# SSD outputs: double-buffered weights, another order on VectorE, and loads signalled and ordered apart

## Chip, cores and metric

The kernel runs on one NeuronCore of a Trainium2 chip. The metric is the device time of one execution in microseconds (us); lower is better. A change is made to one of its stages, and the question is what that does to the time of the whole.

## What is computed

One layer of a hybrid backbone over 2048 latent tokens of width 1024 (plus 256 context tokens): an input projection, a bidirectional Mamba-2 SSD mixer beside a Hyena long convolution, a merge, an output projection and a final norm. The change lies in the part of the SSD mixer that makes its output, chunk by chunk (16 chunks of 128 tokens, 16 heads of 64, 4 groups with a state of 128, two directions):

```python
def ssd_chunked(xdt, a, bmat, cmat, init_state, with_output):
    ...
    seg = a_cs[:, :, :, None] - a_cs[:, :, None, :]
    decay = jnp.exp(jnp.where(lower_tri, seg, -jnp.inf))
    scores = jnp.einsum("bcqgn,bcsgn->bcqsg", cmat, bmat)
    y_diag = jnp.einsum("bcqsg,bcqsgr,bcsgrp->bcqgrp", scores, decay, xdt)
    y_off = jnp.einsum("bcqgn,bcgrpn,bcqgr->bcqgrp", cmat, start_states, jnp.exp(a_cs))
    y = (y_diag + y_off).reshape(bsz, seqlen, *xdt.shape[3:])
...
y_l = d_skip * xs_l            # plus y of both directions
g = y * jax.nn.silu(z.astype(jnp.float32))
```

## The kernel before

The program is a row of phases, each with its own buffers and semaphores and a barrier at its end: modulation, norm, input projection, the Hyena filters and convolutions, then `phase_step_sizes`, `phase_states`, `phase_ssd_outputs` and `phase_merge_output`. Each engine has an instruction list of its own, written out by hand; semaphores order them. All data of the SSD outputs is float32, with `float32r` for the spreads.

`phase_ssd_outputs` (from L1641) goes through the 16 chunks. Everything is emitted per engine, and an engine that waits holds all that stands behind it.

SP issues the loads of chunk c into buffers c % 2: B and C together (`bc`, L1679), x (L1682), the two incoming states `st` (L1683), and z (L1686, already through SiLU). B/C waits until the `incoming` matmuls of chunk c-2 are done, x until GpSimd has used chunk c-2's x, z until both halves of chunk c-2's result `res` exist. B/C and x count on one semaphore, s_ld; both TensorE's scores and GpSimd's inputs wait for both.

GpSimd multiplies, for each chunk, the log decays into the forward mask (`spreads`, L1695, two instructions) and x by dt of either direction and by D (`inputs`, L1705, three instructions). In loop c it does the spreads of chunk c+2, once all segment groups up to chunk c are done, and the inputs of chunk c+1.

TensorE's loop c: `incoming` (L1749, four groups, one per direction and half, into p_off, which has two banks), then for b = 0 to 3: `turn` of chunk c-1 (L1770, b < 2), `segments` of chunk c+1 (L1737: 4 heads' decay exponents, both directions, into p_seg[b % 2]) and `diagonal` of chunk c (L1761: weights times xdt into p_y); last `scores` of chunk c+2 (L1725, B times C into p_sc). Segment group b waits until VectorE has read group b-2 out of the same bank.

ScalarE's loop c: for each b the exponential of chunk c+1's segment group in place (L1806) and a quarter of the backward spreads of chunk c+2 (L1799), then the store of chunk c-1 (L1810).

VectorE's loop c: evacuate the four `incoming` groups times the edge decays into `off` (L1852); `gated` (L1863: turned y times z into `res`) of chunk c-1, first half; y = off[0] + off[1] (L1880); y += x times D (L1883); for b = 0 to 3 `weigh` of chunk c+1 (L1845: exponentials times masked scores into `weight`, two instructions), with the second `gated` after b = 0; `scores` of chunk c+2 (L1834: p_sc times the two masks into `sc`); and y += p_y (L1893). As `weight` is there once, `weigh` b of chunk c+1 waits until diagonal group b of chunk c has read it:

```python
dve.wait_ge(s_exp, 4 * c + b + 1)
if c:
    dve.wait_ge(s_diag, 4 * c + b - 3)
```

Below, "loop c" starts with TensorE's first `incoming` group of chunk c, and +x is x us behind that group's first weight load.

Of the kernel before, what the change touches and what calls it, by code (L numbers as in the profile page):

```python
# [20 lines left out]
ALU = mybir.AluOpType  # L21
ACT = mybir.ActivationFunctionType

P = 128
D = 1024
# [5 lines left out]
NCH = SEQ // CHUNK  # L31
NCC = CTX // CHUNK
HEADS = 16
GROUPS = 4
HPG = HEADS // GROUPS
HD = 64
# [1360 lines left out]
def phase_step_sizes(nc, t, keep, dt_c, dt_s, ssd):  # L1397
# [3 lines left out]
    NT = NCC + NCH  # L1401
    H2 = 2 * HEADS
    with ExitStack() as ctx:
        ph = Phase(nc, "dt", ctx)
# [3 lines left out]
        ps = ph.ps("turned", [P, 2, 512])  # L1408
        sums = [ph.ps(f"sum{i}", [P, 512]) for i in range(6)]
        s_in, s_t, s_v, s_a, s_mm = ph.sem("in"), ph.sem("t"), ph.sem("v"), ph.sem("a"), ph.sem("mm")  # L1410
        dt, a = ssd["dt"], ssd["a"]
        block = ctx.enter_context(nc.Block())

        @block.sync
# [226 lines left out]
def phase_ssd_outputs(nc, t, xbc_s, tok_s, st_s, z_s, g_s, ssd):  # L1641

    with ExitStack() as ctx:
        ph = Phase(nc, "y", ctx)
        bc = ph.sb("bc", [P, 2, 2 * GROUPS, P])
        x = ph.sb("x", [P, 2, D])
        st = ph.sb("st", [P, 2, 2, D])
        z = ph.sb("z", [P, 2, KT, P])
        spread = [ph.sb(f"spread{d}", [P, 2, 2, HEADS, P], F32R) for d in range(2)]
        weight = ph.sb("weight", [P, 2, HEADS, P])  # L1650
        sc = ph.sb("sc", [P, 2, 2, GROUPS, P])
        xdt = ph.sb("xdt", [P, 2, 3, D])
        off = ph.sb("off", [P, 2, D])
        y = ph.sb("y", [P, 2, D])
        res = ph.sb("res", [P, 2, KT, P])
        p_sc = ph.ps("p_sc", [P, 512])
# [1 line left out]
        p_y = ph.ps("p_y", [P, 2, 512])  # L1658
        p_off = ph.ps("p_off", [P, 2, 512])
        p_t = ph.ps("p_t", [P, 512])  # L1660
        s_ld, s_stl, s_zl, s_gst = ph.sems("ld", 2), ph.sems("stl", 2), ph.sems("zl", 2), ph.sems("gst", 2)
        s_sp0, s_sp1, s_xdt, s_scm, s_sc = (ph.sem(n) for n in ("sp0", "sp1", "xdt", "scm", "sc_done"))
        s_seg, s_exp, s_wt, s_diag = (ph.sem(n) for n in ("seg", "exp", "wt", "diag"))
        s_offm, s_off, s_sum, s_y, s_turn, s_res = (ph.sem(n) for n in ("offm", "off_done", "sum", "ydone", "turn", "res_done"))
# [7 lines left out]

        @block.sync
        def _(sp):
            for c in range(NCH):
                q, at = c % 2, slice(c * P, (c + 1) * P)
                if c >= 2:
                    sp.wait_ge(s_offm, 4 * c - 4)
                sp.dma_start(bc[:, q], bc_v[:, :, at]).then_inc(s_ld[q], 16)  # L1679
                if c >= 2:  # L1680
                    sp.wait_ge(s_xdt, 3 * c - 3)
                sp.dma_start(x[:, q, :], x_v[c + NCC, :, 0:D]).then_inc(s_ld[q], 16)  # L1682
                sp.dma_start(st[:, q], st_v[c]).then_inc(s_stl[q], 16)  # L1683
                if c >= 2:
                    sp.wait_ge(s_res, 2 * c - 2)
                sp.dma_start(z[:, q], z_v[:, :, at]).then_inc(s_zl[q], 16)  # L1686

        @block.gpsimd
        def _(pool):
            def spreads(c):  # L1690
                if c >= 2:
                    pool.wait_ge(s_seg, 4 * c - 4)
                for n in range(2):
                    a = parts[n][:, c + NCC, 0:HEADS]
                    nc.gpsimd.tensor_tensor(spread[0][:, c % 2, n], ssd["masks"][:, 0, None, :].to_broadcast([P, HEADS, P]),  # L1695
                                            a[:, :, None].to_broadcast([P, HEADS, P]), ALU.mult).then_inc(s_sp0, 1)

            def inputs(c):
                pool.wait_ge(s_ld[c % 2], 32 * (c // 2) + 32)
                if c >= 2:  # L1700
                    pool.wait_ge(s_diag, 4 * c - 4)
                    pool.wait_ge(s_sum, 2 * c - 2)
                for n in range(3):
                    f = ssd["dt"][:, c + NCC, n * HEADS:(n + 1) * HEADS] if n < 2 else ssd["d_row"][:]
                    nc.gpsimd.tensor_tensor(heads(xdt[:, c % 2, n, :]), heads(x[:, c % 2, :]),  # L1705
                                            f[:, :, None].to_broadcast([P, HEADS, HD]), ALU.mult).then_inc(s_xdt, 1)

            spreads(0)
            spreads(1)
            inputs(0)  # L1710
            for c in range(NCH):
                if c + 2 < NCH:
                    spreads(c + 2)
                if c + 1 < NCH:
                    inputs(c + 1)

        @block.tensor
        def _(pe):
            def scores(c):
                q = c % 2  # L1720
                pe.wait_ge(s_ld[q], 32 * (c // 2) + 32)
                if c:
                    pe.wait_ge(s_sc, 2 * c)
                for g in range(GROUPS):
                    mm = pe.matmul(p_sc[:, g * P:(g + 1) * P], bc[:, q, g, :], bc[:, q, GROUPS + g, :], start=True,  # L1725
                                   stop=True)
                mm.then_inc(s_scm, 1)
# [25 lines left out]
            def diagonal(c, b):  # L1753
                pe.wait_ge(s_wt, 8 * c + 2 * b + 2)
                if b == 0:
                    pe.wait_ge(s_xdt, 3 * c + 2)
                    if c:
                        pe.wait_ge(s_y, c)
                for h in range(4 * b, 4 * b + 4):
                    for d in range(2):  # L1760
                        mm = pe.matmul(p_y[:, h // 8, (h % 8) * HD:(h % 8 + 1) * HD], weight[:, d, h, :],  # L1761
                                       xdt[:, c % 2, d, h * HD:(h + 1) * HD], start=(d == 0), stop=(d == 1))
                mm.then_inc(s_diag, 1)

# [65 lines left out]
        def _(dve):  # L1830
            def scores(c):
                dve.wait_ge(s_scm, c + 1)
                for d in range(2):
                    nc.vector.tensor_tensor(sc[:, c % 2, d], p_sc[:].rearrange("p (g q) -> p g q", g=GROUPS),  # L1834
                                            ssd["masks"][:, 2 * d, None, :].to_broadcast([P, GROUPS, P]),
                                            ALU.mult).then_inc(s_sc, 1)

            def weigh(c, b):
                if b == 0:
                    dve.wait_ge(s_sc, 2 * c + 2)  # L1840
                dve.wait_ge(s_exp, 4 * c + b + 1)
                if c:
                    dve.wait_ge(s_diag, 4 * c + b - 3)
                for d in range(2):
                    nc.vector.tensor_tensor(weight[:, d, 4 * b:4 * b + 4, :], p_seg[b % 2][:].rearrange("p (h q) -> p h q", h=HPG),  # L1845
                                            sc[:, c % 2, d, b, None, :].to_broadcast([P, HPG, P]), ALU.mult).then_inc(s_wt, 1)

            def incoming(c, u):
                d, b = u // 2, u % 2
                dve.wait_ge(s_offm, 4 * c + u + 1)  # L1850
                edge = ssd["edge"][:, c + NCC, d, 8 * b:8 * b + 8]
                nc.vector.tensor_tensor(off[:, d, b * 512:(b + 1) * 512].rearrange("p (h n) -> p h n", n=HD),  # L1852
                                        p_off[:, b, :].rearrange("p (h n) -> p h n", n=HD),
                                        edge[:, :, None].to_broadcast([P, HEADS // 2, HD]), ALU.mult).then_inc(s_off, 1)

# [15 lines left out]
            for c in range(NCH):  # L1871
                q = c % 2
                for u in range(4):
                    incoming(c, u)
                if c:
                    gated(c - 1, 0)
                dve.wait_ge(s_off, 4 * c + 4)
                if c >= 2:
                    dve.wait_ge(s_turn, 2 * c - 2)
                nc.vector.tensor_tensor(y[:, q], off[:, 0, :], off[:, 1, :], ALU.add).then_inc(s_sum, 1)  # L1880
                dve.wait_ge(s_sum, 2 * c + 1)
                dve.wait_ge(s_xdt, 3 * c + 3)
                nc.vector.tensor_tensor(y[:, q], y[:, q], xdt[:, q, 2, :], ALU.add).then_inc(s_sum, 1)  # L1883
                for b in range(4):
                    if b == 1 and c:
                        gated(c - 1, 1)
                    if c + 1 < NCH:
                        weigh(c + 1, b)
                if c + 2 < NCH:
                    scores(c + 2)  # L1890
                dve.wait_ge(s_sum, 2 * c + 2)
                dve.wait_ge(s_diag, 4 * c + 4)
                nc.vector.tensor_tensor(y[:, q], y[:, q], p_y[:].rearrange("p a n -> p (a n)"), ALU.add).then_inc(s_y, 1)  # L1893
            gated(NCH - 1, 0)
            gated(NCH - 1, 1)

# [540 lines left out]

def ssd_buffers(ph):
    NT = NCC + NCH
    ssd = {n: ph.sb(n, [P, NT, 2 * HEADS]) for n in ("dt", "a")}  # L2440
    ssd.update({n: ph.sb(n, [P, NT, 2, HEADS]) for n in ("edge", "tail", "whole")})
    ssd.update(a_hi=ph.sb("a_hi", [P, NT, 2 * HEADS], F32R), a_lo=ph.sb("a_lo", [P, NT, 2 * HEADS]),
               after=ph.sb("after", [P, 2, P], F32R))
    ssd.update(ident=ph.sb("ident", [P, P]), masks=ph.sb("masks", [P, 5, P]), d_row=ph.sb("d_row", [P, HEADS]))
    return ssd
# [14 lines left out]
```

## Time and profile before

| | us |
|---|---|
| median of 3 runs | 3803.88 (3801.89 to 3812.24) |
| the profiled execution, its own time | 3812.66 |
| its span | 3810.5 |
| SSD outputs in it, first load to first load of the next phase | 2861.2 to 3212.4 |

PE is TensorE's matmuls, PEld its weight loads, DVE is VectorE, ACT ScalarE, POOL GpSimd, SP SyncE; SPq and ACTq are the queues in which they issue DMAs. Times in rows of a timeline are us from the start of the span, then the length in us; merged rows give the count at the end (x8), and in brackets how long the engine had been idle and what released it. A tile's name begins with its phase: `y_` for the SSD outputs. A row `A <- B: us, times, longest` of the table of waits says how long A's engine had nothing to do until B released it.

### The profile page before, as it was taken

Reading aid. Unit: us, or ns where it says so; the run is one execution under the profiler, and the core shown is the slowest. Engines: PE = TensorE matmul, PEld = TensorE weight load, DVE = VectorE, ACT = ScalarE, POOL = GpSimd, SP = SyncE. Lnnn points to the kernel's source line nnn. Section 1 sums busy time; section 2 is a strip of 40 time slices with the busy share of each in tenths; the row PEclk is TensorE's granted clock in tenths of the full one; section 3 lists DMA queues with packets and bytes.
Section 4 is the critical chain, followed back from the end, with each engine's and each line's share of the span. In section 5 each row is a group of like instructions: output and inputs, shape, how many; then the busy total and the mean of one; then the engine's idle time right before and its main releaser. Section 6 shows DMA issues by size and latency. Waiting matters only on the chain. (4 is left out here: it accounts for less than half of the span.)

```text
span 3810.5 us, 44950 instructions
## 1 busy us (share of the span) xinstructions
PE 3419.6 (90%) x16246; PEld 2827.6 (74%) x16246; DVE 2272.3 (60%) x2870; ACT 1523.0 (40%) x2933; POOL 1864.7 (49%) x1146
## 2 busy tenths in 40 slices
PE   6799999995999999966998999999577887999998
PEld 2678888884788888854996888887366776788886
DVE  5686885223778852227543666665576675567662
ACT  3423223334332223331775555454346553333332
POOL 0477998775869987721000101100257562445442
PEclk8899999997999999988999999999798998999999
DMA  7444333333343333358997857865594545556562
GB/s 255 154 139 143 116 111 111 111 111 110 105 143 106 111 111 111 111 201 345 279 298 201 186 129 172 183 158 130 178 376 144 161 137 186 171 194 209 184 200 100
DMA packets 406350, 636.47 MB, mean 167 GB/s; under 512 B 154731, under 2 KB 241691, under 8 KB 403091
## 3 DMA queue, kind: packets, MB, share of 16 engines
q1 hardware_dynamic: 305661, 442.22, 38.0%
q10 hardware_dynamic: 91256, 157.83, 11.3%
q0 software_dynamic: 9216, 33.56, 4.0%
q8 instruction: 132, 2.16, 0.3%
q14 instruction: 85, 0.70, 0.1%
HBM read 430.49 MB, written 203.03 MB: 166 GB/s over the span
## 5 line engine op out<-in xcount | busy, mean ns | idle before, releaser
L715 PE MATMUL pl_bank<-hl_hi,pl_a_hi 128*128 128x512 f32 x2056 | 811.9, 395 | 69.6 <-DVE hl_lo L354 47.0
L717 PE MATMUL pl_bank<-hl_hi,pl_a_lo 128*128 128x512 f32 x2056 | 804.2, 391 | 0.0
L716 PE MATMUL pl_bank<-hl_lo,pl_a_hi 128*128 128x512 f32 x2056 | 803.8, 391 | 0.0
L715 PEld LDWEIGHTS pl_bank<-hl_hi,pl_a_hi 128*128 128x128 f32 x2056 | 388.1, 189 | 152.8 <-DVE hl_lo L354 39.2
L678 POOL TENSOR_TENSOR pl_a_lo<-pl_sums,pl_a_hi 128x512 fp32r<-128x512 f32 x288 | 435.5, 1523 | 129.3 <-ACT pl_a_hi L743 129.2
L717 PEld LDWEIGHTS pl_bank<-hl_hi,pl_a_lo 128*128 128x128 f32 x2056 | 388.1, 189 | 82.2
L716 PEld LDWEIGHTS pl_bank<-hl_lo,pl_a_hi 128*128 128x128 f32 x2056 | 388.6, 189 | 78.5
L743 ACT ACTIVATE pl_a_hi<-pl_sums 128x512 fp32r<-128x512 f32 x288 | 181.9, 633 | 511.6 <-PE pl_bank L717 464.2
L2022 POOL TENSOR_TENSOR mo_w_lo<-mo_w,mo_w_hi 128x1024 fp32r<-128x1024 f32 x96 | 237.5, 2477 | 280.5 <-ACT mo_w_hi L2093 280.5
L678 POOL TENSOR_TENSOR pl_a_lo<-pl_w,pl_a_hi 128x512 fp32r<-128x512 f32 x220 | 306.8, 1408 | 102.6 <-ACT pl_a_hi L743 102.3
L2050 PE MATMUL mo_bank<-mo_hi,mo_w_hi 128*128 128x512 f32 x768 | 306.8, 400 | 23.4 <-POOL mo_w_lo L2022 18.6
L885 DVE SCALAR_TENSOR_TENSOR pl_res<-pl_raw,pl_taps,pl_res 128x1023 f32<-128x1023 f32 (+1 forms) x160 | 312.6, 1954 | 3.0
L2051 PE MATMUL mo_bank<-mo_lo,mo_w_hi 128*128 128x512 f32 x768 | 301.5, 393 | 0.0
L2052 PE MATMUL mo_bank<-mo_hi,mo_w_lo 128*128 128x512 f32 x768 | 301.4, 392 | 0.0
L1393 DVE TENSOR_TENSOR conv_prod<-conv_bank,conv_spec 128x512 f32<-128x512 f32 x256 | 173.1, 689 | 160.5 <-PE conv_bank L1286 132.2
L743 ACT ACTIVATE pl_a_hi<-pl_w 128x512 fp32r<-128x512 f32 x220 | 138.0, 629 | 293.2 <-PE pl_bank L717 284.5
L1346 ACT COPY conv_v<-conv_bank 128x256 f32<-128x256 f32 x256 | 154.2, 602 | 223.6 <-PE conv_bank L1297 223.6
L1205 POOL DMA_DIRECT2D conv_gin<-u_s x32 | 36.7, 1150 | 382.1 <-DVE conv_x L1358 382.1
L1198 POOL DMA_DIRECT2D conv_x<-u_s x16 | 18.6, 1162 | 385.6 <-POOLq L67 264.3
L2050 PEld LDWEIGHTS mo_bank<-mo_hi,mo_w_hi 128*128 128x128 f32 x768 | 145.4, 189 | 59.1 <-issue 18.5
L1111 DVE COPY spec_y<-spec_bank 64x256 f32<-64x256 f32 x256 | 109.4, 427 | 120.5 <-PE spec_bank L1085 118.5
L843 DVE TENSOR_TENSOR pl_raw<-pl_bank,pl_r 128x512 f32<-128x512 f32 x72 | 49.8, 692 | 209.7 <-PE pl_bank L717 183.5
(247 smaller groups left out, 7049.9 us busy)
## 6 DMA issues: line engine op xcount, KB each, us to landing
pl_w<-in_w_rec SPq DMA_DIRECT2D x146, 512.0 KB, 3.5
conv_spec<-spec_s SPq DMA_DIRECT2D x248, 256.0 KB, 6.0
mo_w<-in_w_br SPq DMA_DIRECT2D x96, 512.0 KB, 3.8
kern_s<-taps_res SPq DMA_DIRECT2D x16, 2048.0 KB, 7.0
spec_xin<-kern_s SPq DMA_DIRECT2D x64, 512.0 KB, 5.4
spec_s<-spec_res ACTq DMA_DIRECT2D x128, 256.0 KB, 4.0
st_xb<-tok_s SPq DMA_DIRECT2D x36, 768.0 KB, 7.2
g_s<-pl_res ACTq DMA_DIRECT2D x32, 512.0 KB, 3.0
```

The source lines that it names most:

```text
L678: nc.gpsimd.tensor_tensor(a_lo[:, n % NS, :], s, a_hi[:, n % NS, :].bitcast(F32), ALU.subtract).then_inc(s_lo, 1)
L715: pe.matmul(out, a_hi[:, q, m], op_hi[:, b, k, :], start=(i == 0 and k == 0), stop=False)
L716: pe.matmul(out, a_hi[:, q, m], op_lo[:, b, k, :], start=False, stop=False)
L717: mm = pe.matmul(out, a_lo[:, q, m], op_hi[:, b, k, :], start=False, stop=(i == len(terms) - 1 and k == KQ - 1))
L743: nc.scalar.activation(a_hi[:, n % NS, :], src, ACT.Copy).then_inc(s_hi, 1)
L885: nc.vector.scalar_tensor_tensor(out=dst, in0=src[:, i:i + width], scalar=taps[i], in1=dst, op0=ALU.mult, op1=ALU.add).then_inc(s_conv, 1)
L1346: nc.scalar.copy(v[:, :, k], bank[2 + k % 2][:, 0:CB]).then_inc(s_vm, 1)
L1393: nc.vector.tensor_tensor(prod[:, n % 4], bank[ubank[k % 4]][:, None, 0:CB].to_broadcast([P, 2, CB]), spec[:, n // 2 % SLOT, :, k % 2], AL ...
L2022: nc.gpsimd.tensor_tensor(w_lo[:, s % 3, :], w[:, s % 3, :], w_hi[:, s % 3, :].bitcast(F32), ALU.subtract).then_inc(s_wlo, 1)
L2050: pe.matmul(bank[s % 4][:], w_hi[:, q, m], hi[:, slot, k, :], start=(k == 0), stop=False)
L2051: pe.matmul(bank[s % 4][:], w_hi[:, q, m], lo[:, slot, k, :], start=False, stop=False)
L2052: mm = pe.matmul(bank[s % 4][:], w_lo[:, q, m], hi[:, slot, k, :], start=False, stop=(k == KT - 1))
```

## The change

- `weight` gets a second home: chunk c uses half c % 2, and `weigh` of chunk c waits for the diagonal groups of chunk c-2 instead of c-1.
- VectorE's y += p_y moves ahead of the masks of `scores(c + 2)`.
- B/C get a semaphore of their own, s_bc; s_ld counts x alone. Scores wait for s_bc, GpSimd's inputs for s_ld.
- SP issues z of chunk c-1 behind the states of chunk c.
- `off` keeps only one direction; the other is evacuated straight into y. The wait on s_turn moves ahead of that, and the evacuation into `off` waits for the previous chunk's first sum. y = y + off takes the place of y = off[0] + off[1].
- The log decays `a` become a buffer of `phase_step_sizes` alone, in place of one that lives through all three SSD phases.

```diff
@@ phase_step_sizes
-        dt, a = ssd["dt"], ssd["a"]
+        dt, a = ssd["dt"], ph.sb("steps_a", [P, NCC + NCH, 2 * HEADS])
@@ phase_ssd_outputs
-        weight = ph.sb("weight", [P, 2, HEADS, P])
+        weight = ph.sb("weight", [P, 2, 2, HEADS, P])
-        off = ph.sb("off", [P, 2, D])
+        off = ph.sb("off", [P, D])
-        s_ld, s_stl, s_zl, s_gst = ph.sems("ld", 2), ...
+        s_bc, s_ld, s_stl, s_zl, s_gst = ph.sems("bc_in", 2), ph.sems("ld", 2), ...
@@ sync
+            def load_z(c):
+                if c >= 2:
+                    sp.wait_ge(s_res, 2 * c - 2)
+                sp.dma_start(z[:, c % 2], z_v[:, :, c * P:(c + 1) * P]).then_inc(s_zl[c % 2], 16)
+
             for c in range(NCH):
...
-                sp.dma_start(bc[:, q], bc_v[:, :, at]).then_inc(s_ld[q], 16)
+                sp.dma_start(bc[:, q], bc_v[:, :, at]).then_inc(s_bc[q], 16)
...
                 sp.dma_start(st[:, q], st_v[c]).then_inc(s_stl[q], 16)
-                if c >= 2:
-                    sp.wait_ge(s_res, 2 * c - 2)
-                sp.dma_start(z[:, q], z_v[:, :, at]).then_inc(s_zl[q], 16)
+                if c:
+                    load_z(c - 1)
+            load_z(NCH - 1)
@@ gpsimd, inputs
-                pool.wait_ge(s_ld[c % 2], 32 * (c // 2) + 32)
+                pool.wait_ge(s_ld[c % 2], 16 * (c // 2) + 16)
@@ tensor, scores and diagonal
-                pe.wait_ge(s_ld[q], 32 * (c // 2) + 32)
+                pe.wait_ge(s_bc[q], 16 * (c // 2) + 16)
-                        ... weight[:, d, h, :],
+                        ... weight[:, c % 2, d, h, :],
@@ vector, weigh
-                if c:
-                    dve.wait_ge(s_diag, 4 * c + b - 3)
+                if c >= 2:
+                    dve.wait_ge(s_diag, 4 * c + b - 7)
-                    nc.vector.tensor_tensor(weight[:, d, 4 * b:4 * b + 4, :], ...
+                    nc.vector.tensor_tensor(weight[:, c % 2, d, 4 * b:4 * b + 4, :], ...
@@ vector, incoming
-                nc.vector.tensor_tensor(off[:, d, b * 512:(b + 1) * 512]...
+                dst = (y[:, c % 2], off[:])[d]
+                if u == 0 and c >= 2:
+                    dve.wait_ge(s_turn, 2 * c - 2)
+                nc.vector.tensor_tensor(dst[:, b * 512:(b + 1) * 512]...
@@ vector, the loop
                 for u in range(4):
+                    if u == 2 and c:
+                        dve.wait_ge(s_sum, 2 * c - 1)
                     incoming(c, u)
...
-                if c >= 2:
-                    dve.wait_ge(s_turn, 2 * c - 2)
-                nc.vector.tensor_tensor(y[:, q], off[:, 0, :], off[:, 1, :], ALU.add).then_inc(s_sum, 1)
+                nc.vector.tensor_tensor(y[:, q], y[:, q], off[:], ALU.add).then_inc(s_sum, 1)
...
-                if c + 2 < NCH:
-                    scores(c + 2)
                 dve.wait_ge(s_sum, 2 * c + 2)
                 dve.wait_ge(s_diag, 4 * c + 4)
                 nc.vector.tensor_tensor(y[:, q], y[:, q], p_y[:].rearrange("p a n -> p (a n)"), ALU.add).then_inc(s_y, 1)
+                if c + 2 < NCH:
+                    scores(c + 2)
@@ ssd_buffers
-    ssd = {n: ph.sb(n, [P, NT, 2 * HEADS]) for n in ("dt", "a")}
+    ssd = {"dt": ph.sb("dt", [P, NT, 2 * HEADS])}
```

## Rows read from the trace of the kernel before

**Rows 1.** The page: busy time of each engine, share of the span
```profile
PE 3419.6 (90%) x16246; PEld 2827.6 (74%) x16246; DVE 2272.3 (60%) x2870; ACT 1523.0 (40%) x2933; POOL 1864.7 (49%) x1146
```

**Rows 2.** Timeline of PE: first `incoming` group of loops 1, 14 and 15
```profile
2899.86 1.89 PE L1749 MATMUL y_p_off<-y_st,y_bc 128*128 128x256 f32 x8
...
3173.31 1.89 PE L1749 MATMUL y_p_off<-y_st,y_bc 128*128 128x256 f32 x8
...
3190.06 1.95 PE L1749 MATMUL y_p_off<-y_st,y_bc 128*128 128x256 f32 x8
```

**Rows 3.** Stretches of loops 1 and 14: length, busy PE, PEld, DVE, ACT, POOL; clock; DMA share
```profile
2899.80:2923.00 23.20, 16.98 (x114) 15.16 (x114) 17.18 (x21) 12.28 (x39) 16.85 (x7) 0.99 0.35 110
...
3173.30:3190.00 16.70, 15.32 (x106) 13.79 (x104) 12.31 (x17) 2.33 (x4) 4.66 (x3) 1.00 0.30 94
```

**Rows 4.** Waits, 2866 to 3212 us: total, times, longest
```profile
PE y_p_sc L1725 <- DMA y_x<-tok_s: 37.5, 14, 7.7
...
DVE y_weight L1845 <- PE y_p_y L1761: 47.3, 37, 1.9
...
SPq L1686 <- DVE y_res L1863: 258.9, 14, 25.4
```

**Rows 5.** Timeline: one chunk's loads and the scores behind them
```profile
3060.31 0.36 SPq L1686 DMA_DIRECT2D y_z<-z_s  x1
...
3060.71 0.58 SPq L1679 DMA_DIRECT2D y_bc<-xbc_s  x1
...
...
3068.88 1.69 PE L1725 MATMUL y_p_sc<-y_bc 128*128 128x128 f32 x8 [3.48 <-DMA y_x<-tok_s]
```

**Rows 6.** Timeline of loop 14, whose scores waited least
```profile
3172.31 0.97 PEld L1725 LDWEIGHTS y_p_sc<-y_bc 128*128 128x128 f32 x8 [1.20 <-DMA y_x<-tok_s]
...
3173.20 1.60 PEld L1749 LDWEIGHTS y_p_off<-y_st,y_bc 128*128 128x128 f32 x8
...
3175.84 1.28 DVE L1852 TENSOR_TENSOR y_off<-y_p_off,ssd_edge 128x512 f32<-128x512 f32 x2
...
3176.58 1.59 PEld L1749 LDWEIGHTS y_p_off<-y_st,y_bc 128*128 128x128 f32 x8 [1.78 <-DVE y_off L1852]
...
3179.82 1.21 DVE L1880 TENSOR_TENSOR y_y<-y_off 128x1024 f32<-128x1024 f32 x1
...
3184.57 0.76 PEld L1737 LDWEIGHTS y_p_seg<-y_spread,ssd_after 128*128 128x128 f32 x4
...
3187.28 0.76 PEld L1737 LDWEIGHTS y_p_seg<-y_spread,ssd_after 128*128 128x128 f32 x4
...
3188.53 0.58 ACT L1806 ACTIVATE y_p_seg<-y_p_seg 128x512 f32<-128x512 f32 x1 [2.14 <-PE y_p_seg L1737]
...
3190.33 1.29 DVE L1845 TENSOR_TENSOR y_weight<-y_p_seg,y_sc 128x512 f32<-128x512 f32 x2 [1.43 <-PE y_p_y L1761]
```

**Rows 7.** Line L1679, the B/C load, 16 times: issue to landing
```profile
DMA to landing us min/median/max: 3.9/5.4/10.0
```

**Rows 8.** Timeline of the stage's start: first segment group
```profile
2870.82 3.75 PE L1737 MATMUL y_p_seg<-y_spread,ssd_after 128*128 128x512 f32 x8 [2.25 <-ACT y_spread L1799]
```

**Rows 9.** Timeline of loop 1: GpSimd, y's sums, the second segment group
```profile
2897.43 3.61 POOL L1695 TENSOR_TENSOR y_spread<-ssd_masks,ssd_a_hi 128x2048 fp32r<-128x2048 f32 x1 [1.62 <-PE y_p_seg L1737]
...
2904.56 3.76 POOL L1705 TENSOR_TENSOR y_xdt<-y_x,ssd_dt 128x1024 f32<-128x1024 f32 x2
...
2906.69 2.72 DVE L1880 TENSOR_TENSOR y_y<-y_off 128x1024 f32<-128x1024 f32 x1
...
2908.28 2.88 POOL L1705 TENSOR_TENSOR y_xdt<-y_x,ssd_d_row 128x1024 f32<-128x1024 f32 x1
...
2909.44 2.81 DVE L1883 TENSOR_TENSOR y_y<-y_y,y_xdt 128x1024 f32<-128x1024 f32 x1
...
2913.50 1.21 PE L1737 MATMUL y_p_seg<-y_spread,ssd_after 128*128 128x512 f32 x4 [1.85 <-DVE y_weight L1845]
```

**Rows 10.** Timeline: score weight loads after the longest wait
```profile
3025.88 1.78 PEld L1725 LDWEIGHTS y_p_sc<-y_bc 128*128 128x128 f32 x8 [3.92 <-DMA y_x<-tok_s]
```

More of the change, by code:

```diff
@@ L1660, in phase_ssd_outputs @@
         p_t = ph.ps("p_t", [P, 512])
-        s_ld, s_stl, s_zl, s_gst = ph.sems("ld", 2), ph.sems("stl", 2), ph.sems("zl", 2), ph.sems("gst", 2)
+        s_bc, s_ld, s_stl, s_zl, s_gst = ph.sems("bc_in", 2), ph.sems("ld", 2), ph.sems("stl", 2), ph.sems("zl", 2), ph.sems("gst", 2)
         s_sp0, s_sp1, s_xdt, s_scm, s_sc = (ph.sem(n) for n in ("sp0", "sp1", "xdt", "scm", "sc_done"))
@@ L1760, in diagonal @@
                     for d in range(2):
-                        mm = pe.matmul(p_y[:, h // 8, (h % 8) * HD:(h % 8 + 1) * HD], weight[:, d, h, :],
+                        mm = pe.matmul(p_y[:, h // 8, (h % 8) * HD:(h % 8 + 1) * HD], weight[:, c % 2, d, h, :],
                                        xdt[:, c % 2, d, h * HD:(h + 1) * HD], start=(d == 0), stop=(d == 1))
@@ L1841, in weigh @@
                 dve.wait_ge(s_exp, 4 * c + b + 1)
-                if c:
-                    dve.wait_ge(s_diag, 4 * c + b - 3)
+                if c >= 2:
+                    dve.wait_ge(s_diag, 4 * c + b - 7)
                 for d in range(2):
-                    nc.vector.tensor_tensor(weight[:, d, 4 * b:4 * b + 4, :], p_seg[b % 2][:].rearrange("p (h q) -> p h q", h=HPG),
+                    nc.vector.tensor_tensor(weight[:, c % 2, d, 4 * b:4 * b + 4, :], p_seg[b % 2][:].rearrange("p (h q) -> p h q", h=HPG),
                                             sc[:, c % 2, d, b, None, :].to_broadcast([P, HPG, P]), ALU.mult).then_inc(s_wt, 1)
@@ L1851, in incoming @@
                 edge = ssd["edge"][:, c + NCC, d, 8 * b:8 * b + 8]
-                nc.vector.tensor_tensor(off[:, d, b * 512:(b + 1) * 512].rearrange("p (h n) -> p h n", n=HD),
+                dst = (y[:, c % 2], off[:])[d]
+                if u == 0 and c >= 2:
+                    dve.wait_ge(s_turn, 2 * c - 2)
+                nc.vector.tensor_tensor(dst[:, b * 512:(b + 1) * 512].rearrange("p (h n) -> p h n", n=HD),
                                         p_off[:, b, :].rearrange("p (h n) -> p h n", n=HD),
```

## The prediction

> **What bounds the kernel now.** The page first: TensorE has work in 90% of the span [rows 1], but the edit touches one stage, the SSD outputs, and what it is worth is read there. TensorE's group of `incoming` matmuls marks the chunk loops: it first starts at 2899.86 in loop 1, at 3173.31 in loop 14 and at 3190.06 in loop 15 [rows 2]. Thirteen loops (1 to 13) so take 273.45 us, 21.03 each; loop 14, which has no `scores` left, takes 16.75. The stretches of loops 1 and 14 show 23.2 and 16.7 us with 17.0 and 15.3 of PE work and a granted clock of 0.99 and 1.00 [rows 3]: idle time, not more work, makes the difference. The table of waits names what TensorE lacks: 37.5 us (14 times) at the scores, L1725, for the load of x. VectorE waits 47.3 us in `weigh` (L1845) for the diagonal matmuls, and SP's queue stands 258.9 us at L1686, the z load, until `res` is there [rows 4].
>
> One chunk in order of time shows how these hang together [rows 5]. z goes out at 3060.31, when `gated` has freed its buffer; B/C for the next chunk goes right behind it at 3060.71, and x and states behind that, though their own buffers were free earlier. Scores start at 3068.88 after 3.48 us of nothing, on one semaphore for B/C and x. So the load order, not an engine's rate, ends each chunk.
>
> **A loop without the load wait.** Loop 14 is nearly that [rows 6]. Counting from the weight load of its first `incoming` group (3173.20): VectorE still has the two masks and y+=p_y ahead of it, so evacuation starts at +2.64 (3175.84) and TensorE gets its third `incoming` group at +3.38 (3176.58) instead of about +1.6. y's first sum starts at +6.62 and, as each takes 1.2, `weigh` 0 can at +9.0; segment group 2 at +11.37, group 3 at +14.08, next loop at +16.81. With scores (0.97 of weight load, first at 3172.31, next group 0.89 later) such a loop is 17.8 us. Thirteen of them are 231.4; the real ones have 42 us more, of which 37.5 - 7.7 = 29.8 are the thirteen load waits (the longest of the 14, 7.7, is before the loops), the rest low clock after them and late segment groups. How the rest is divided does not matter below, as the new loop is built up from loop 14, not down from the old ones.
>
> **The change, part by part.**
> *B and C signalled apart, z last.* B/C(c+1) now waits only for chunk c-1's `incoming` matmuls. In loop 14's terms these end near +5; the z load needs `gated`'s second half, behind `weigh` 0 and so at +10.9 at the earliest. So B/C goes out some 6 us earlier. x and states follow within 2 us, as before (two DMAs issued, none added). B/C took 3.9 to 10.0 us to land [rows 7], so it is there by +15 at worst; scores want it near +17. All of the 42 us goes. z(c-1) is issued when res(c-3) is complete, about a loop and a half before its `gated`; at B/C's times to landing (z is of the same size) it has some 10 us to spare. If that cover went, VectorE would stand in `gated` with everything queued behind it. What is late next is VectorE.
>
> *Weights with two homes.* 47.3 us of VectorE's waits go, but not of the time: TensorE's segment and diagonal groups follow each other without a gap at 2.71 us a pair (3184.57 to 3187.28, [rows 6]), and `weigh` is needed only two groups later. Its use is at the end of the loop: `weigh` 3 is bound by the exponential (segment group 3 at S, exponential at S+1.25, `weigh` at S+1.95 to S+3.15 [rows 6]) instead of by the diagonal at S+3.05.
>
> *y ahead of the masks.* y+=p_y then runs S+3.15 to S+4.27, masks to S+5.48, first evacuation there. The next loop starts at S+3.7 (2.71 + 0.97), so evacuation starts at +1.8 instead of +2.64 and everything up to y's sums moves forward. That is 0.84; ScalarE, which puts spreads between its exponentials, can come a little late with the last one, so I take 0.7 a loop: 13 x 0.7 = 9.1. The same is 0.6 in loop 14 and, without scores and masks, 1.2 in loop 15.
>
> *`off` halved, y written directly, one wait on s_sum and s_turn's moved.* Same four evacuations and same additions, same sizes. Both waits are on things finished about a loop earlier: nothing. *`a` made local:* only addresses. The start is unchanged: the first segment group waited for ScalarE's spreads at 2870.82 [rows 8], not for a load; and loop 0 had no load wait.
>
> **What comes back: GpSimd.** Its two spreads (3.61 each) start when the last segment group is through, and three multiplies of 1.88 (3.76 for two) follow. Loop 1, whose scores had not waited, shows that phase: spreads at 2897.43 (-2.3 of the loop's first weight load, 0.11 before its first matmul), multiplies from 2904.56, i.e. +4.8 [rows 9]. There y's sums, which alone take 1.21 [rows 6], took 2.72 and 2.81: the first ended 1.1 after GpSimd's second multiply (near 2908.3), the second 1.1 after the third, which itself took 2.88. Segment group 2 stood 1.85 us for `weigh` 0. In other loops the load wait lets GpSimd's multiplies pass first, as in loop 14. Now every loop has loop 1's phase. With y's halves ready at +5.9 (6.62 - 0.7): first multiply to +6.65, sum 1 to +7.75, second multiply to +9.6, sum 2 to +10.7, `weigh` 0 to +11.9, group 2 at +11.95 where TensorE would be free at 10.67. Cost 1.28 x 13 = 16.6.
>
> With both sums at loop 14's 1.21 instead, `weigh` 0 would start at +8.3, TensorE would not wait, and the 16.6 would be nil; that is the other end. The end above is GpSimd going first each time, rival 2. I take the aligned case, as rows 9 are the nearest thing to the new loop. The Trainium skill, "SBUF — State Buffer", section "SBUF: two separate sides", calls the port pair that VectorE (with two SBUF inputs) and GpSimd share an exclusive lock held for the whole instruction; by that rule the 16.6 are paid, by a port that let both run they would be nil. The trace agrees with the lock (2.72 and 2.88 in rows 9).
>
> **Sum.** A loop becomes 17.8 - 0.7 + 1.25 = 18.35. It is also one ring: segment group 3, 1.4 (3.7 - 2.3), spreads 7.13, multiply 1.88, sum 1.1, multiply 1.88, sum 1.1, `weigh` 1.2, group 2, 2.71: 18.4. So 273.45 - 13 x 18.35 = 34.9; with 0.6 and 1.2 for the last two loops, 36.7, call it 37. The profiled execution took 3812.66 (span 3810.5), which makes 3775.7; it is 8.8 over the median of the three runs, 3803.88, from which I take the same 37: 3766.9.
>
> **Rivals.**
> 1. *The lock is cheap* (the multiplies and sums miss each other, or seldom meet). For it: in loop 14 the sums ran in 1.21. Against: there GpSimd had no spreads left to do; elsewhere it was the load wait that moved them apart. 17.1 a loop: 273.45 - 222.3 = 51.2, +1.8: 3751. Chance 0.15.
> 2. *GpSimd keeps the ports through all three multiplies, or low clock remains in part.* Ring: 1.4 + 7.13 + 5.65 + 1.1 + 1.1 + 1.2 + 2.71 = 20.3 a loop; gain 0.73 x 13 + 1.8 = 11.3: 3793. Against: rows 9, where GpSimd's third multiply took 2.88 because a sum went ahead. Between this and the forecast, at 19.3 a loop, it is 3780. Chance 0.16 together, a quarter of it at the far end.
> 3. *The loads stay late*: the earlier issue only lets B/C, x and states meet other transfers, and scores still wait. Against: DMA engines are busy about a third of these stretches [rows 3] and 6 us are gained, against waits of 3.48 in rows 5 and 37.5/14 = 2.7 on average [rows 4]. Only 0.7 x 13 + 1.8 = 10.9 is left: 3793. Chance 0.07. That the change does not do what it says (x's semaphore still holding scores) is excluded by the diff: `scores` waits on s_bc alone.
> 4. *Slower: TensorE's clock.* Behind a wait of 3.92 us, 8 score weight loads took 1.78 us, against 0.97 at full clock [rows 6, 10]: 1.2 in place of 2.4 GHz. If the two short waits that each loop now has (about 0.9 at `incoming` 2, 1.3 at segment group 2) kept the clock low over the work behind them, each us of full-speed work would cost 0.84 more. Slower by 0.3% needs a loop of 21.9, 3.6 over the forecast: 4.3 us of work at 1.2 GHz in every loop. Beyond that point it decides; at 6 us a loop is 23.4, 3833. Against: loop 1 had a wait of 1.85 us in its middle and a clock of 0.99, loop 14 one of 1.78 and 1.00 [rows 3, 6, 9]. Chance 0.04.
>
> **Numbers.** Forecast 0.58, rivals 0.15, 0.16, 0.07, 0.04. About 0.3% (11.4 us) is what a measurement of this kernel can tell from no change, so faster means under 3792.5: the forecast, rival 1, and most of rival 2: 0.58 + 0.15 + 0.13, say 0.86. Same: the rest of 2, and 3: 0.10. Slower 0.04, rival 4. Range 3748 to 3788: rival 1 and the middle of rival 2 are in it, rivals 3 and 4 and the far end of 2 left out.
>
> **What the profile after would show.** No wait of PE at L1725 for a DMA but the first; SP waiting longest at the B/C line for `incoming`; `weigh` waiting for ScalarE, not for the diagonal; y's sums at 1.7 to 1.8 and 2.8 us in most chunks, with a segment group waiting about 1.3 us for `weigh` 0 in each; loops of 18.3; clock over 0.97 in the stage. I am wrong if loops are near 17 (lock), or scores still wait, or waits of the size removed appear at L1749, L1737 or the z load.

## The result, and the profile after

The changed kernel takes 3772.87 us (median of 4 runs, 3767.63 to 3775.77) against 3806.12 for the kernel before (4 runs, 3801.89 to 3812.24): 33.3 us less, ratio 0.9907 with a 95% interval of 0.9895 to 0.9919. The forecast was 3767, 37 less, in a range of 3748 to 3788. The profiled execution took 3775.77, with a span of 3773.6.

Of the 36.9 us between the two spans, 29.1 lie in the SSD outputs (first load to first load of the next phase: 351.2 before, 322.1 after). 5.8 us passed ahead of the stage, where nothing but addresses changed; in the other profiles of this study, whose work there is the same, the stage starts anywhere between 2851.25 and 2868.25, so that part is scatter. The last 2.0 us lie behind the stage. The profiled execution is the slowest of the changed kernel's four, at a mean granted clock of 0.955 against 0.957 in the other three, so figures from its trace are those of one execution.

The page, TensorE's first `incoming` group of loops 1 and 14 (L1754 in the changed kernel), and waits (TensorE's two rows over loops 1 to 13, the other two over 2866 to 3180 us):

```profile
PE 3407.6 (90%) x16246; PEld 2820.1 (75%) x16246; DVE 2291.6 (61%) x2870; ACT 1523.7 (40%) x2933; POOL 1889.8 (50%) x1146
```

```profile
2894.05 1.89 PE L1754 MATMUL y_p_off<-y_st,y_bc 128*128 128x256 f32 x8
...
3140.81 1.89 PE L1754 MATMUL y_p_off<-y_st,y_bc 128*128 128x256 f32 x8
```

```profile
PE y_p_seg L1742 <- DVE y_weight L1850: 13.1, 13, 1.2
PE y_p_off L1754 <- DVE y_y L1860: 7.6, 13, 0.6
...
DVE y_weight L1850 <- ACT y_p_seg L1811: 44.4, 25, 5.0
...
SPq L1684 <- PE y_p_off L1754: 166.1, 14, 19.9
```

Thirteen loops take 246.76 us, 18.98 each, against 273.45 and 21.03 [rows 2]; the scores' wait for a load [rows 4] is gone, SP now stands at the B/C line, and `weigh` waits for ScalarE's exponential. In their place is, in each loop, one wait of 1.0 us on average of segment group 2 for `weigh` 0, and one of 0.6 at the third `incoming` group. The pattern of [rows 9] is now in every loop: y's second sum takes 2.81 us in all thirteen. Loop 3, in order of time:

```profile
2933.12 1.60 PEld L1754 LDWEIGHTS y_p_off<-y_st,y_bc 128*128 128x128 f32 x8
...
2934.37 3.61 POOL L1700 TENSOR_TENSOR y_spread<-ssd_masks,ssd_a_lo 128x2048 fp32r<-128x2048 f32 x1
...
2935.01 1.27 DVE L1860 TENSOR_TENSOR y_y<-y_p_off,ssd_edge 128x512 f32<-128x512 f32 x2
...
2935.75 1.59 PEld L1754 LDWEIGHTS y_p_off<-y_st,y_bc 128*128 128x128 f32 x8 [1.02 <-DVE y_y L1860]
...
2937.93 4.75 POOL L1710 TENSOR_TENSOR y_xdt<-y_x,ssd_dt 128x1024 f32<-128x1024 f32 x2
...
2938.98 1.94 DVE L1888 TENSOR_TENSOR y_y<-y_y,y_off 128x1024 f32<-128x1024 f32 x1
...
2940.95 2.81 DVE L1891 TENSOR_TENSOR y_y<-y_y,y_xdt 128x1024 f32<-128x1024 f32 x1
...
2942.65 2.88 POOL L1710 TENSOR_TENSOR y_xdt<-y_x,ssd_d_row 128x1024 f32<-128x1024 f32 x1
...
2945.02 1.21 PE L1742 MATMUL y_p_seg<-y_spread,ssd_after 128*128 128x512 f32 x4 [1.06 <-DVE y_weight L1850]
```

The loop's first weight load is at 2933.12. Evacuation starts at +1.89, the first sum at +5.86 and, taking 1.94, ends at +7.8; GpSimd's multiplies start at +4.8, the second sum takes 2.81, and segment group 2 stands 1.06 us and starts at +11.9. The prediction had +1.8, +5.9, +7.75, +4.8, 2.8 and +11.95.

But not every loop is like this. The thirteen lengths are 21.4, 17.8, 18.2, 18.2, 19.8, 21.4, 17.7, 18.2, 18.2, 21.4, 18.0, 18.2, 18.2. The stretches of loops 1, 3 and 5 (length; busy PE, PEld, DVE, ACT, POOL; clock; DMA share), and the diagonal group behind segment group 2 in loops 1 and 3:

```profile
2893.90:2915.40 21.50, 19.81 (x115) 17.83 (x115) 16.02 (x20) 12.39 (x39) 15.26 (x6) 0.84 0.44 147
...
2933.10:2951.30 18.20, 16.51 (x114) 14.85 (x113) 15.71 (x20) 11.61 (x37) 14.70 (x6) 1.00 0.55 174
...
2969.60:2989.40 19.80, 18.11 (x115) 16.23 (x114) 15.83 (x20) 11.86 (x38) 14.72 (x6) 0.91 0.48 160
```

```profile
2906.75 3.74 PEld L1766 LDWEIGHTS y_p_y<-y_xdt,y_weight 128*128 128x128 f32 x16
...
2945.82 1.99 PEld L1766 LDWEIGHTS y_p_y<-y_xdt,y_weight 128*128 128x128 f32 x16
```

16 weight loads take 3.74 us in loop 1 and 1.99 in loop 3: TensorE is at 1.2 GHz there, and the granted clock of the whole loop is 0.84 instead of 1.00. What the engine did just before was to stand 1.06 us at segment group 2. It stood as long in loop 3, though, and there the clock did not fall.

### The profile page after: what moved, and what is told of

It is laid out like the page before. It is cut to its first block and busy times, and to the rows that moved or that the text cites. A ratio compares the mean times of both kernels' runs of the same rounds, so it can differ in the third digit from the quotient of the medians.

```text
span 3773.6 us, 44962 instructions
## 1 busy us (share of the span) xinstructions
PE 3407.6 (90%) x16246; PEld 2820.1 (75%) x16246; DVE 2291.6 (61%) x2870; ACT 1523.7 (40%) x2933; POOL 1889.8 (50%) x1146
## 5 line engine op out<-in xcount | busy, mean ns | idle before, releaser
L1205 POOL DMA_DIRECT2D conv_gin<-u_s x32 | 36.7, 1150 | 383.4 <-DVE conv_x L1358 383.4
L2058 PEld LDWEIGHTS mo_bank<-mo_hi,mo_w_hi 128*128 128x128 f32 x768 | 144.9, 189 | 58.2 <-issue 18.3
```

The lines of the kernel that those rows point to most:

```text
L2058: pe.matmul(bank[s % 4][:], w_hi[:, q, m], hi[:, slot, k, :], start=(k == 0), stop=False)
```

## The experiments

Two things were open. Do y's sums and GpSimd's instructions take turns, whole instruction by whole instruction, and does that set the 18.2, so that small shifts of the sums cost nothing or a whole multiply (theory B)? Or do the parts simply add up (theory A)? And where do the slow loops come from (theory C: from TensorE's idle time)? All ratios are against the kernel before, run beside. "Stage" is as above, "loop" the mean of loops 1 to 13, both from the one profiled execution; the medians are of 4 runs, in loads_only, homes_only, one_home and loads_only_fill of 10.

| kernel | median us | ratio (95%) | stage us | loop us |
|---|---|---|---|---|
| before | 3806.1 | | 351.2 | 21.03 |
| changed | 3772.9 | 0.9907 (0.9895 to 0.9919) | 322.1 | 18.98 |
| loads_only | 3812.3 | 1.0009 (0.9999 to 1.0019) | 359.4 | 21.60 |
| homes_only | 3802.3 | 0.9987 (0.9978 to 0.9997) | 347.3 | 20.83 |
| one_home | 3815.0 | 1.0021 (1.0011 to 1.0030) | 358.7 | 21.58 |
| masks_first | 3769.2 | 0.9902 (0.9887 to 0.9917) | 314.4 | 18.26 |
| z_first | 3778.4 | 0.9929 (0.9911 to 0.9946) | 321.4 | 18.88 |
| one_sem | 3771.1 | 0.9910 (0.9887 to 0.9934) | 325.3 | 19.24 |
| gp_inputs_first | 3877.6 | 1.0182 (1.0165 to 1.0199) | 420.8 | 26.03 |
| fill | 3766.0 | 0.9898 (0.9883 to 0.9913) | 313.6 | 18.22 |
| loads_only_fill | 3798.7 | 0.9980 (0.9970 to 0.9989) | 341.5 | 20.08 |
| weigh_first | 3752.6 | 0.9855 (0.9840 to 0.9870) | 297.3 | 17.08 |
| masks_next | 3740.3 | 0.9824 (0.9810 to 0.9839) | 284.3 | 16.23 |

### loads_only: the load part alone

The kernel before with s_bc, `load_z` and the two changed load waits of the diff (GpSimd's inputs and the scores), and nothing else of it.

> Only the loads are changed (B/C on its own semaphore, z last); weights have one home and the masks stay ahead of y. Theory A (the load waits were the price, the order on VectorE is worth just the 0.7 us by which it shifts each loop): loops 1 to 13 near 18.2 + 0.7 = 18.9 us, time near 3782. Theory B (what counts is whether y's first sum starts before GpSimd's first multiply is done, near +6.7 of the loop; if it starts later, GpSimd takes the ports twice more and the loop is one multiply, 1.9 us, longer): y's first sum is ready at +6.6 to +6.9, mostly too late, loops near 20.2, time near 3797.

3812.3: not faster than before, perhaps a little slower. Theory A's 3782 is out. The loads do come early (the scores' wait for them is gone from the loops), and yet the loops take 21.6. Loop 6 of it:

```profile
3003.15 1.60 PEld L1754 LDWEIGHTS y_p_off<-y_st,y_bc 128*128 128x128 f32 x8
...
3007.96 3.77 POOL L1710 TENSOR_TENSOR y_xdt<-y_x,ssd_dt 128x1024 f32<-128x1024 f32 x2
...
3010.09 2.72 DVE L1885 TENSOR_TENSOR y_y<-y_off 128x1024 f32<-128x1024 f32 x1
...
3012.84 2.81 DVE L1888 TENSOR_TENSOR y_y<-y_y,y_xdt 128x1024 f32<-128x1024 f32 x1
...
3016.90 1.36 PEld L1742 LDWEIGHTS y_p_seg<-y_spread,ssd_after 128*128 128x128 f32 x4 [1.99 <-DVE y_weight L1850]
...
3018.35 3.75 PEld L1766 LDWEIGHTS y_p_y<-y_xdt,y_weight 128*128 128x128 f32 x16
```

y's first sum comes at +6.94, 0.2 us after GpSimd's first multiply has ended; it waits for the second one (2.72 in all), the other for the third (2.81). Segment group 2 stands 1.85 us and starts at +13.75 instead of +11.9, and behind it the 16 weight loads take 3.75 us, at 1.2 GHz; the loop lasts 25.8. Its loops go between 17.9 to 20.1 and 23.3 to 25.8; behind each of the four slowest (24.0 to 25.8) TensorE is late and GpSimd ahead, as it was behind a load wait, and the next loop takes 18.0. Theory B was right on the missed multiply and too low by what low clock adds.

### one_home and masks_first: which part brings the sum forward

```diff
# one_home, on the changed kernel
-                if c >= 2:
-                    dve.wait_ge(s_diag, 4 * c + b - 7)
-                    ... weight[:, c % 2, d, ...]
+                if c:
+                    dve.wait_ge(s_diag, 4 * c + b - 3)
+                    ... weight[:, 0, d, ...]
# masks_first, on the changed kernel
+                if c + 2 < NCH:
+                    scores(c + 2)
                 dve.wait_ge(s_sum, 2 * c + 2)
                 ...
-                if c + 2 < NCH:
-                    scores(c + 2)
```

> The changed kernel with one home for the weights again (y stays ahead of the masks). The last weigh waits for the diagonal, and the one before y ends about 1.1 us later: evacuation near +2.9, y's first sum near +6.9. Theory A: at most 1 us a loop, 13 us, 3786. Theory B: it misses the first multiply, 1.9 us a loop or more, 3797.

> The changed kernel with the masks ahead of y += p_y again (weights keep two homes). The first evacuation then starts near +2.5 of the loop instead of +1.8 and y's first sum is ready near +6.6. Theory A: 0.6 to 0.7 us a loop, 9 us in all, 3782. Theory B: on the edge; if the sum still comes before the end of GpSimd's first multiply, nothing in most loops (the ring through GpSimd has its length anyway) and 3773 to 3776; if it misses, 1.9 us a loop and 3797.

one_home loses the whole gain and more (3815.0): theory B, plus low clock again, at 21.58 a loop just where loads_only is. masks_first loses nothing (3769.2; its interval overlaps the changed kernel's). Its loops are 18.2 to 18.3, all thirteen. Loop 3 of it, from 2931.90:

```profile
2931.90 1.60 PEld L1754 LDWEIGHTS y_p_off<-y_st,y_bc 128*128 128x128 f32 x8
...
2936.71 4.79 POOL L1710 TENSOR_TENSOR y_xdt<-y_x,ssd_dt 128x1024 f32<-128x1024 f32 x2
...
2938.52 1.22 DVE L1888 TENSOR_TENSOR y_y<-y_y,y_off 128x1024 f32<-128x1024 f32 x1
```

y's first sum starts at +6.62, just before GpSimd's first multiply ends (about +6.7), takes 1.22 and goes ahead of the second; in the long loops of loads_only and one_home it comes at +6.94 and waits for the second. So the ring through GpSimd (spreads, multiplies, y's two sums, `weigh` 0, segment groups 2 and 3, and the spreads again) keeps its length. The 0.7 us of later evacuation comes as a longer wait at the `incoming` group and a shorter one at segment group 2, and the clock stays up: the thirteen loops take 237.4 us against the changed kernel's 246.8. So y ahead of the masks is worth nothing here (in the profiled executions it even costs those 9 us, which the medians do not resolve), and the two homes are what brings the sum in time.

### homes_only: the other half alone

The kernel before with two homes and the smaller `off`, but the loads and the masks' place of before.

> The kernel before with the two homes for the weights (and the smaller off) alone; loads and the masks' place as before. The scores still wait for x at the end of each loop and the masks, y and the evacuation stand behind them, so the earlier weigh 3 gains nothing: loops near 21, 3800 to 3808. If the two homes are what matters by themselves, as one_home's loss suggests at first sight: 3780 or less.

3802.3, as expected, loops 20.83, with 31.2 us of TensorE's waits in the thirteen loops still for x. Neither half gains more than 0.13% by itself. masks_first is just these two halves together and gains 0.98%: each is hidden behind the other's wait.

### z_first and one_sem: place or signal

```diff
# z_first, on the changed kernel: z back in its place
-                if c:
-                    load_z(c - 1)
-            load_z(NCH - 1)
+                if c >= 2:
+                    sp.wait_ge(s_res, 2 * c - 2)
+                sp.dma_start(z[:, q], z_v[:, :, at]).then_inc(s_zl[q], 16)
# one_sem, on the changed kernel: B/C and x on s_ld again
-                sp.dma_start(bc[:, q], bc_v[:, :, at]).then_inc(s_bc[q], 16)
+                sp.dma_start(bc[:, q], bc_v[:, :, at]).then_inc(s_ld[q], 16)
-                pe.wait_ge(s_bc[q], 16 * (c // 2) + 16)
+                pe.wait_ge(s_ld[q], 32 * (c // 2) + 32)
```

> The changed kernel with z loaded in its old place, before the next chunk's B/C; B/C keep their own semaphore. Both theories: B/C go out only after the second gated, near +12.5, and land 5 to 6 us later, when scores want them at +17: a wait of about 1 to 2 us in each loop and low clock behind some, 3785 to 3805. If the signalling apart was what counted, and not the place of z, it stays at 3773.

> The changed kernel with B/C and x on one semaphore again; z stays last. If the place of z is what counts: x lands some 7 us after the issue near +5, long before scores want it at +17, so nothing changes, 3773 within 6. If the signalling apart counts: scores wait for x, 2 to 3 us a loop, 3800 or more.

one_sem is at 3771.1, no different: with z last, the separate signal is worth nothing. z_first, at 3778.4, is less bad than expected:

```profile
PE y_p_sc L1730 <- DMA y_bc<-xbc_s: 13.7, 13, 2.0
PE y_p_seg L1742 <- DVE y_weight L1850: 7.8, 13, 1.2
PE y_p_off L1754 <- DVE y_y L1860: 3.1, 11, 0.6
```

The scores wait 1.05 us a loop for B/C, but the other two waits shrink from 20.7 (13.1 + 7.6) to 10.9 us: the loop through GpSimd takes 18.2 anyhow, and the load wait mostly fills time that was idle already. Its interval overlaps the changed kernel's, so a loss of z's old place is likely but small as long as B/C alone are waited for. That z first and one semaphore together cost more is what homes_only shows, at 3802.3: it differs from masks_first (3769.2) by that pair alone.

### gp_inputs_first: the lock itself

```diff
             for c in range(NCH):
-                if c + 2 < NCH:
-                    spreads(c + 2)
                 if c + 1 < NCH:
                     inputs(c + 1)
+                if c + 2 < NCH:
+                    spreads(c + 2)
```

> The changed kernel with GpSimd's three multiplies of a chunk ahead of its two spreads. Lock theory (one instruction at a time has the port, the sums wait for the whole of GpSimd's running one): the multiplies run from about -1 to +4.8 of the loop, the two 3.6 us spreads from +4.8, and both sums fall on spreads: the first ends near +9.5, the second near +14.2, weigh 0 near +15.4; loops near 21.7, time near 3818. If the sums merely share the port's rate, or if the order on GpSimd does not matter because its work per loop is the same 12.9 us: 3773.

The same instructions in another order on GpSimd cost 105 us against the changed kernel (3877.6). In one of its loops:

```profile
3001.30 4.59 POOL L1700 TENSOR_TENSOR y_spread<-ssd_masks,ssd_a_lo 128x2048 fp32r<-128x2048 f32 x1
...
3002.46 4.51 DVE L1891 TENSOR_TENSOR y_y<-y_y,y_xdt 128x1024 f32<-128x1024 f32 x1
...
3008.22 1.35 PEld L1742 LDWEIGHTS y_p_seg<-y_spread,ssd_after 128*128 128x128 f32 x4 [4.97 <-DVE y_weight L1850]
```

The second sum, 1.23 us of work, takes 4.51: it waits for the whole of a spread, which the first sum had itself held up (4.59 instead of 3.61), and segment group 2 stands 4.83. Waiting for an instruction's end, whatever its length, is what a shared rate would not do. The Trainium skill ("SBUF — State Buffer", "SBUF: two separate sides") says that the loser of the port pair that VectorE and GpSimd share fully blocks; this trace agrees, with 4.51 for 1.23. The size was missed: 21.7 a loop was expected, 26.0 on average measured (22.6 to 27.5). Segment group 2 comes at +15.5 in this loop, and the expectation had `weigh` 0 near +15.4; the rest is again low clock behind the longer wait (0.79 over the thirteen loops).

### fill and loads_only_fill: the clock

Four (seven) matmuls whose result nobody reads, just ahead of segment group 2, where TensorE would stand anyway:

```diff
+                if c and b == 2:
+                    pe.wait_ge(s_sc, 2 * c + 2)
+                    for g in range(4):      # 7 in loads_only_fill
+                        pe.matmul(p_sc[:, g % 4 * P:(g % 4 + 1) * P], bc[:, c % 2, 0, :], bc[:, c % 2, GROUPS, :],
+                                  start=True, stop=True)
```

> The changed kernel with four idle score matmuls (0.95 us, their result is never read) on TensorE just ahead of segment group 2, where it stands 1.2 us in each loop. Theory C (the low clock behind some of these waits comes of TensorE's idle time there): the filled wait no longer drops the clock, loops 1, 5, 6 and 10 shrink from 19.8 to 21.4 to 18.2, the thirteen loops take 237 instead of 247 us, time near 3763. Rival (the clock falls for another reason, such as the load of the whole loop): the loops stay as they are or get longer, 3773 or more.

> loads_only with seven such idle matmuls (1.7 us) ahead of segment group 2, where it stands 1.9 us. The wait of 2.1 us at the third incoming group stays. Theory C: loops fall from 21.6 on average to the 20.1 of those with full clock, time near 3793; this splits loads_only's time into 20.1 of missed port turns and 1.5 of clock. If the wait at the incoming group is what drops the clock: no change, 3812.

Work that is thrown away makes both kernels faster. In fill all thirteen loops take 18.2, and 236.8 in all, 10 us less than the changed kernel's 246.8 (stage 313.6 against 322.1; the medians, 3766.0 and 3772.9, have overlapping intervals, so it is the loops that show it). In loads_only_fill all thirteen take 20.1, and the ratio goes from 1.0009 to 0.9980, outside each other's intervals. Waits of fill in the thirteen loops, then of loads_only_fill:

```profile
PE y_p_off L1759 <- DVE y_y L1865: 8.2, 13, 0.6
```

```profile
PE y_p_off L1759 <- DVE y_off L1862: 22.1, 13, 1.7
PE y_p_seg L1747 <- DVE y_weight L1855: 3.1, 13, 0.2
```

Theory C holds in this form: in these two kernels the clock no longer falls once the wait ahead of segment group 2 is filled; with the wait unfilled it fell behind some of them and not behind others. The wait of 1.7 us at the third `incoming` group is still there in loads_only_fill, and the granted clock is 1.00 in all its loops. The filling also cuts loads_only's loop in two: 20.1 from the missed multiply, 1.5 from the clock.

### weigh_first and masks_next: taking the sums off TensorE's path

```diff
# weigh_first, on the changed kernel, VectorE's loop
+                weigh(c + 1, 0)
                 ... y[:, q], y[:, q], off[:], ALU.add ...
+                weigh(c + 1, 1)
+                gated(c - 1, 1)
                 ... y[:, q], y[:, q], xdt[:, q, 2, :], ALU.add ...
+                weigh(c + 1, 2)
+                weigh(c + 1, 3)
-                for b in range(4): ...
# masks_next: as well, behind gated(c - 1, 0)
-            scores(1)                  # ahead of the loop
...
+                if c + 1 < NCH:
+                    scores(c + 1)
...
-                if c + 2 < NCH:
-                    scores(c + 2)
```

> The changed kernel with VectorE's order in the loop turned: weigh 0, first sum, weigh 1, second gated, second sum, weigh 2 and 3. The sums take as long as before, but no segment group waits for weigh 0. Theory B and the reading that low clock follows that wait: loops of 17.1 to 17.3 and no loop of 21.4, time near 3750. If low clock has nothing to do with that wait, three loops stay 3 us long: 3758. If TensorE is held by something else (ScalarE's exponentials at 2.85 us a group): 3765 to 3773.

> weigh_first with the masks moved behind the first gated of the next loop, so that evacuation starts at about +1.2: TensorE waits neither at the third incoming group nor at segment group 2. Loops of 16.2 to 16.6, time near 3741; if VectorE (14.2 us of work a loop and 2 to 3 of port waits) is now the bound, 17.0 and 3748, no better than weigh_first.

Both come out as expected: 17.08 and 16.23 a loop, 3752.6 and 3740.3. In weigh_first only the `incoming` wait is left (10.0 us in the 13 loops), in masks_next TensorE's matmuls leave no gap at all:

```profile
PE y_p_off L1754 <- DVE y_y L1860: 10.0, 13, 0.9
```

```profile
core 0: us, PE busy (x) PEld busy (x) DVE busy (x) ACT busy (x) POOL busy (x), PEclk, DMA share, GB/s
2940.00:3100.00 160.00, 160.00 (x1104) 144.99 (x1104) 140.55 (x188) 113.27 (x354) 136.19 (x50) 1.00 0.60 194
```

```profile
2959.96 1.60 PEld L1754 LDWEIGHTS y_p_off<-y_st,y_bc 128*128 128x128 f32 x8
...
2964.77 3.76 POOL L1710 TENSOR_TENSOR y_xdt<-y_x,ssd_dt 128x1024 f32<-128x1024 f32 x2
...
2967.14 0.77 PEld L1742 LDWEIGHTS y_p_seg<-y_spread,ssd_after 128*128 128x128 f32 x4
...
2967.63 1.98 DVE L1891 TENSOR_TENSOR y_y<-y_y,y_off 128x1024 f32<-128x1024 f32 x1
...
2968.49 2.88 POOL L1710 TENSOR_TENSOR y_xdt<-y_x,ssd_d_row 128x1024 f32<-128x1024 f32 x1
...
2969.86 0.76 PEld L1742 LDWEIGHTS y_p_seg<-y_spread,ssd_after 128*128 128x128 f32 x4
...
2971.33 1.21 DVE L1898 TENSOR_TENSOR y_y<-y_y,y_xdt 128x1024 f32<-128x1024 f32 x1
```

GpSimd's multiplies and VectorE's sums still meet (1.98 instead of 1.21 for the first), but segment group 2 at 2969.86 (+9.9 of the loop from 2959.96) follows group 1 at 2967.14 by 2.72, one pair's length, without waiting. masks_next beats the changed kernel by 32.6 us, as much again as the change brought, and is the fastest kernel here, 1.8% under the kernel before.

## Why the prediction was right, and where not

*The loads.* Right as to place and time: B/C go out at +4.65 in loop 3, no scores wait. Wrong in what it gave the step credit for: "All of the 42 us goes." Alone, the step gives nothing (loads_only, 1.0009). And 42 us did not all go: four of the thirteen loops kept 1.6 to 3.2 us of low clock, 10 us together (a loop behind a slow one can be up to 0.6 shorter). The waits behind which the clock used to fall were gone, but the new wait at segment group 2, 1.06 us each time, was enough in loops 1, 5, 6 and 10. The prediction had named that mechanism as rival 4, with loop 1's 0.99 against it, and low clock "in part" in rival 2 (a loop of 19.3), and forecast a clock over 0.97; it is 0.95 over 2940 to 3100. One loop was too little to go by: in loads_only seven loops have loop 1's two waits (1.70 and 1.85 us), and six of them a granted clock of 0.75 to 0.85. This is the mis-sized term, put at nothing in the sum: 18.35 a loop forecast, 18.2 at full clock, 18.98 with it.

*Weights with two homes.* "Its use is at the end of the loop", and folded with the masks' place into 0.7 us a loop. The 1.1 us by which it brings `weigh` 3 forward decides whether y's first sum still meets the end of GpSimd's first multiply; without it a loop is 1.9 us longer at full clock (20.1 against 18.2) and loses the clock besides. One_home puts the part's worth at 42 us, not at 9. The prediction saw the ring and both its lengths (18.4, and 20.3 as rival 2), but not which edit chose between them.

*y ahead of the masks.* 9.1 us were booked, nothing was measured (masks_first). In a ring through GpSimd's instructions an earlier start of the sums, short of the next instruction boundary, only turns into waiting. The sum survived this because the same 0.7 a loop lengthens the wait booked against GpSimd: 17.8 - 0.7 + 1.25 and 17.8 + 0.55 are the same 18.35. So the loop's length came out right, and its division among the edits wrong.

*GpSimd.* The 16.6 us "cost" is the ring, and right to 0.15 us a loop. That elsewhere the load wait let GpSimd's multiplies pass first was half right: in the kernel before, y's second sum took 2.81 us in two loops only (1 and 10), but the first took 1.4 to 2.9 in nine of the thirteen. Loops 14 and 15 and the loop's end gave 0.8 and 1.6, for 0.6 and 1.2 booked.

*The start, the two waits moved, `a` made local.* Nothing to be seen, as said: from the stage's first load to loop 0 19.68 us before, 19.66 after, and in loops 1 to 13 VectorE's evacuation waits for the `incoming` matmuls alone. They were not run by themselves.

So 36.7 us were forecast in the stage and 29.1 came: 10 less by the clock, 2 more by loops of 18.2 instead of 18.35. That the two spans still differ by 36.9, the forecast's 37, is luck: 7.8 of them lie outside the stage. By the medians it is 33.3.

## What to carry to other kernels

When VectorE adds two SBUF tensors while GpSimd runs, count in GpSimd's instructions, not in microseconds: what matters is behind which of them the sum lands, so shifts of a few tenths are worth nothing or a whole instruction. Take such a sum off the path of the engine that bounds the loop (here by doing the step that TensorE needs first) before tuning when it starts. And try halves of a change both alone and left out: two edits that alone gave nothing and 0.13% gave 37 us together (masks_first), and a third that looked alike gave nothing at all.

## What the runs showed that was not expected

A wait of 1.06 us of TensorE, once in an 18 us loop, was at times enough for the granted clock to fall, and a pair of segment and diagonal groups then took up to 5.1 instead of 2.9 us, first start to last end. Filling that wait with 1.1 us of useless matmuls kept the clock at full level in all thirteen loops and won 10 us in the stage; 1.8 us of them, in a kernel with longer waits, made it 0.3% faster. Neither the sum of the waits nor the longest one decides by itself: loads_only_fill kept 25.2 us of waits in thirteen loops, one of 1.7 us in each, and a clock of 1.00. And masks_first, whose waits in the loop are of about the same sum (22.4 against 20.7 us in thirteen loops) but lie otherwise, never lost the clock:

```profile
PE y_p_off L1754 <- DVE y_y L1860: 17.9, 13, 1.4
PE y_p_seg L1742 <- DVE y_weight L1850: 4.5, 13, 0.4
```

Which spread of idle time is safe was not tried further.
